# Transposing normalised rows by DMA transfers instead of TensorE, and reordering one chunk's bias rows

## The edit

The transposes of `x1b` leave TensorE, and the copies into `x1T` leave ScalarE. SyncE issues one transposing DMA transfer for each of the 16 tiles, SBUF to SBUF, each after the one before has landed and after the last merge tile of its half. The transposed tiles take no PSUM bank any more, and in the plan the step stands at slot 13 instead of 14, with its weight of 2 gone. Apart from that, the transposition and the moves of chunk 2's bias rows are put in the plan after the third V tile of chunk 2 instead of behind the keys of chunk 3; attention on chunk 2 is still let go after those keys.

```diff
     def gate_rows(c):
         take("gT", c)
         put("gT", c)
         P.ended("gT", c)
-        done.add(("R", c))
...
         for g in range(3):
             yield from u_tile(2, g)
             yield from v_tile(2, g + 1)
+            if g == 1:
+                gate_rows(2)
         yield from u_tile(2, 3)
...
         yield from kq(3, (1, 0))
-        gate_rows(2)
-        yield 2
+        done.add(("R", 2))
         yield from u_tile(3, 2)
...
-        defer(9, lambda: gate_rows(3))
+        defer(9, lambda: (gate_rows(3), done.add(("R", 3))))
...
     def o_tr(t):
-        take("tr", t)
         put("tr", t)
-        P.ended("tr", t)
...
-                  (12, lambda t: put("oD", t)), (14, o_tr))
+                  (12, lambda t: put("oD", t)), (13, o_tr))
...
                     fn(t0 + tl)
-                    if fn is o_tr:
-                        n += 2.0
...
# TensorE
-            elif k == "tr":
-                t, = a
-                take_bank(st)
-                e.wait_ge(x1b_out, nth["oD", t] + 1)
-                pT = ps[bank[st]][:, :].bitcast(BF16)
-                for dt in range(8):
-                    i = eng.transpose(pT[:, dt * 128:(dt + 1) * 128], x1b[t % 2][:, dt * 128:(dt + 1) * 128], identb[:])
-                i.then_inc(tile_done, 1)
...
-                    e.wait_ge(tr_out, nth["tr", half * 8 + 4 * c + 3] + 1)
+                    e.wait_ge(x1T_in, 16 * (half * 8 + 4 * c + 4))
...
# ScalarE
                 if t >= 2:
-                    e.wait_ge(tile_done, tile_no["tr", t - 2] + 1)
+                    e.wait_ge(x1T_in, 16 * (t - 1))
                 act(x1b[t % 2][:, :], row[t % 4][:, :], AF.Copy).then_inc(x1b_out, 1)
-            elif k == "tr":
-                t, = a
-                tl = t % 8
-                tile_ready("tr", t)
-                src = ps[bank[st]][:, :].bitcast(BF16).rearrange("p (a b) -> p a b", b=128)
-                act(x1T[t // 8][:, :, tl * 128:(tl + 1) * 128], src, AF.Copy).then_inc(tr_out, 1)
...
# SyncE
+            elif k == "tr":
+                t, = a
+                tl = t % 8
+                e.wait_ge(x1b_out, nth["oD", t] + 1)
+                if t > 0:
+                    e.wait_ge(x1T_in, 16 * t)
+                e.wait_ge(tile_done, tile_no["yp", t // 8, 7, 1] + 1)
+                eng.dma_start_transpose(out=x1T[t // 8][:, :, tl * 128:(tl + 1) * 128], in_=x1b[t % 2][:, :]).then_inc(x1T_in, 16)
```

More of the change, by code:

```diff
@@ L608, in build_program @@
     out_done = [sem(f"out_done{i}") for i in range(4)]
+    x1T_in = sem("x1T_in")
     wda_in = [sem(f"wda_in{i}") for i in range(6)]
@@ L614, in build_program @@
     c_spread, kmeaned, v_out, u_out, uh_out, pl_out = (sem(n) for n in ("c_spread", "kmeaned", "v_out", "u_out", "uh_out", "pl_out"))
-    bT_out, expd, tanhd, normed_row, x1b_out, tr_out = (sem(n) for n in ("bT_out", "expd", "tanhd", "normed_row", "x1b_out", "tr_out"))
+    bT_out, expd, tanhd, normed_row, x1b_out = (sem(n) for n in ("bT_out", "expd", "tanhd", "normed_row", "x1b_out"))
     conv0, gelud, rooted = sem("conv0"), sem("gelud"), sem("rooted")
@@ L652, in released @@
             return res_out, nth[("oR",) + a] + 1
-        if k == "tr":
-            return tr_out, nth[tile] + 1
         if k == "fa":
```

## What the kernel has to compute

```python
z = x @ w_in                                   # q, k, v (8 heads of 64), pool 512, gates 2 x 1024
gate = einsum('bhsd,bhnd->bhsn', q, mean_of_each_256_key_block(k))   # block scores
sel  = top_k(past blocks by gate, 3)           # each query: own block (causal) + 3 past blocks
y_attn = softmax(q . k over own and chosen blocks) @ v
y_pool = multiscale_pool(u_pool)
mix = (sigmoid(g_a) * (y_attn @ w_a) + sigmoid(g_p) * (y_pool @ w_p)) @ w_out
x1  = layer_norm(ALPHA * x + mix)              # normalised rows
a   = causal_depthwise_conv3(x1 @ w_ffn_gate)  # 1024 -> 2816
out = layer_norm(ALPHA * x1 + (gelu(a) * (x1 @ w_ffn_up)) @ w_ffn_down)
```

## Baseline

| | |
|---|---|
| time, median of 3 runs (lowest to highest) | 984.4 us (980.49 to 1101.81) |
| time of the profiled execution | 980.48 us |
| its span, slowest core (all cores) | 978.9 us (972.1 to 978.9) |
| busy share: TensorE, VectorE, ScalarE, GpSimd | 95%, 60%, 47%, 23% |
| chain that ended last, by engine | PE 80%, DMA 6%, DVE 4%, issue 4%, SPq 2% |
| TensorE's longest waits for one thing | xT transfers 14.8 us, `q<-bT` 11.3 us |
| DMA, from issue to landing | `out<-row` 256 KB 2.0 us; `x1s<-row` 512 KB 2.9 us; `wgu` 512 KB 6.2 us |

### One profiled run, no edit

The page is one execution under the profiler, slowest core; times in us unless marked ns, Lnnn a source line. Parts: engine busy times, 40 slices in busy tenths (PEclk is TensorE's granted clock), DMA queues, the critical chain, the costliest instruction groups (busy, mean ns, idle before and its releaser), DMA issues.

```text
span 978.9 us, 15852 instructions; the slowest of 8 cores (972.1 to 978.9 us)
## 1 busy us (share of the span) xinstructions
PE 929.7 (95%) x5014; PEld 474.2 (48%) x5014; DVE 585.9 (60%) x1055; ACT 458.8 (47%) x839; POOL 227.7 (23%) x233
## 2 busy tenths in 40 slices
PE   3998998699999999999999999999999999999997
PEld 1444554466666664444444444444444444444443
DVE  6838766364533332566368788763777666664766
ACT  2255677467777762244544565661003555554000
POOL 5624645112111122254413323220000000000000
PEclk9999999799999999999999999999999999999999
DMA  8972100322211139565366664599334645450221
GB/s 132 187 128 55 54 3 24 72 49 53 49 33 34 33 74 196 139 179 136 113 124 151 134 136 90 99 215 168 108 108 129 103 70 84 69 86 1 96 99 65
DMA packets 30960, 94.87 MB, mean 97 GB/s; under 512 B 4880, under 2 KB 8336, under 8 KB 30240
## 3 DMA queue, kind: packets, MB, share of 16 engines
q0 software_dynamic: 12688, 52.70, 32.3%
q1 hardware_dynamic: 18192, 41.17, 13.2%
HBM read 125.11 MB, written 16.78 MB: 145 GB/s over the span
## 4 chain that ended last, share of the span: by engine, by line
PE 80%; DMA 6%; DVE 4%; issue 4%; SPq 2%; POOL 2%; ACT 1%; DVEq 0%; ACTq 0%; POOLq 0%
PE ps L704 79%; DMA wout<-wout 3%; SPq L1449 2%; DMA xT<-xT 2%; DMA q<-hst 1%; POOL P L1328 1%; DVE t L1071 1%; DMA q<-bT 1%; PE ps L872 1%; DVE cbuf L1074 1%; DVE hT L1071 1%; ACT cbuf L912 0%; DVE row L1074 0%; DVE PT L1071 0%; DVE nt L1190 0%
## 5 line engine op out<-in xcount | busy, mean ns | idle before, releaser
L704 PE MATMUL ps<-x1T,wgu 128*128 128x512 bf16 x1408 | 311.2, 379 | 4.6 <-DVE hT L1071 4.2
L704 PEld LDWEIGHTS ps<-x1T,wgu 128*128 128x128 bf16 x1408 | 136.9, 98 | 172.2 <-issue 9.4
L1074 DVE SCALAR_TENSOR_TENSOR cbuf<-abuf,small,cbuf 128x512 f32<-128x512 f32 x176 | 145.5, 827 | 99.3 <-ACT cbuf L912 89.0
L912 ACT ACTIVATE PT<-ps 128x512 bf16<-128x512 f32 (+1 forms) x288 | 154.2, 572 | 95.5 <-PE ps L704 92.8
L704 PE MATMUL ps<-xT,wm 128*128 128x512 bf16 x512 | 126.2, 379 | 0.0
L704 PE MATMUL ps<-q,k 72*128 72x256 bf16 x576 | 107.7, 268 | 14.5 <-DMA q<-bT 11.3
L704 PE MATMUL ps<-PT,Vp 128*128 128x256 bf16 (+1 forms) x584 | 106.2, 265 | 5.5 <-DVE PT L1071 5.4
L912 ACT ACTIVATE abuf<-ps 128x512 f32<-128x512 f32 x88 | 52.4, 596 | 109.7 <-PE ps L704 106.4
L1325 POOL DMA_DIRECT2D wgu<-wgu x44 | 24.0, 546 | 292.0 <-PE ps L704 291.8
L704 PEld LDWEIGHTS ps<-q,k 72*128 72x128 bf16 x576 | 55.7, 98 | 61.8 <-issue 17.7
L1328 POOL TENSOR_TENSOR mix<-m,m 128x512 bf16<-128x512 f32 x32 | 41.6, 1300 | 178.2 <-DVE m L1074 178.2
(11 more groups left out here) (111 smaller groups left out, 1042.2 us busy)
## 6 DMA issues: line engine op xcount, KB each, us to landing
wgu<-wgu POOLq DMA_DIRECT2D x44, 512.0 KB, 6.2
wm<-wm POOLq DMA_DIRECT2D x16, 768.0 KB, 7.1
xres<-x SPq DMA_DIRECT2D x16, 512.0 KB, 5.8
x1s<-row SPq DMA_DIRECT2D x16, 512.0 KB, 2.9
row<-x1s SPq DMA_DIRECT2D x16, 512.0 KB, 4.6
out<-row SPq DMA_DIRECT2D x32, 256.0 KB, 2.0
wda<-wd POOLq DMA_DIRECT2D x5, 512.0 KB, 7.6
wdb<-wd POOLq DMA_DIRECT2D x3, 768.0 KB, 20.4
```

Source lines behind the costliest of these rows:

```text
L704: return eng.matmul(out, lhsT, rhs, start=start, stop=stop)
L912: return eng.activation(out=out, in_=in_, func=func, bias=bias, scale=scale)
L1074: return eng.scalar_tensor_tensor(out=out, in0=in0, scalar=scalar, in1=in1, op0=op0, op1=op1)
```

## Forecast, written ahead of the run

TensorE, busy for 95% of the span, was taken to bound the kernel. The terms -13 (pause), +3 (new waits), -7.2 (transposes) and +1 (FFN's start) gave -16 us, hence 967 us, range 957 to 986.

## Timing with the edit

Change in run time: -1.4%.

The changed kernel takes 968.73 us (median; 965.48 to 970.62), the kernel before 982.77 us beside it (980.49 to 984.4); the ratio is 0.9856, 95% interval 0.9809 to 0.9903. Runs that took over 1.5% more than the fastest of their kernel are left out of every time from here on: one of the kernel before (1101.81 us) and one of each of the first two experiments (1052.25 and 1011.13 us). The ratios are not the quotients of the medians given. The profiled execution took 970.62 us.

The account below looks back on a forecast made before the run.

Parts of the forecast that it names:

- The end of the wait and of the slow matmuls behind it, -13 us: Start of third chunk's attention: bias moves ahead of the keys return nearly all of 11.3 us waiting plus 1.7 us slowness.
- A new wait for VectorE's choice of blocks, 2 us, and 1 us of small waits: Before the moved transposition TensorE waits 2 us for VectorE; small waits that the pause hid take 1 us.
- Eight transposes in 0.45 us, sixteen groups, -7.2 us: Transposes of x1b: sixteen groups of 0.45 us leave TensorE, all in stretches it bounds, returning 7.2 us.
- The start of the FFN, +1 us: FFN's start: 256 KB transfers fit between tiles even at three times a plain one's 2.0 us; 1 us added.
- The slow case of the prediction: First half's eight chained transfers at some 12 us each end near 503 us, FFN ready at 463; kernel about 1003 us.

Follow-up runs that it names:

- the first two experiments: Kernel before with only the bias part of the change: 974.91 us, ratio 0.9906; changed kernel with the bias part undone, transfers only: 977.1 us, ratio 0.9949.

## Looking back

### Why the prediction was right

The main cause is the order of SyncE's queue. The moves of the third chunk's bias rows stood behind key moves whose data was not ready, and TensorE waited 10.3 to 12.5 us for them on every core. The bias part of the change alone took the kernel from 982.31 to 974.91 us (ratio 0.9906); reordering nothing but SyncE's list gave 971.71 us (0.9871), with that wait gone. The transposing transfers alone gave 977.1 us (0.9949), and the two parts multiply to 0.9855, against the measured 0.9856. The prediction was 967 us in a range of 957 to 986, from a sum of -16 us (from 984.4 us that sum gives 968); the times moved by 14.0 us, from 982.77 to 968.73.

- *The end of the wait and of the slow matmuls behind it, -13 us.* Right. With only SyncE's order changed, the stretch from the first to the last score fell from 304.5 to 292.0 us, 12.5 us. In the kernel before, the granted clock was 0.50 around that pause on every core and stayed there for 3.0 to 5.6 us after it (the prediction took 3.4), so the pause cost its own 10.3 to 12.5 us and 1.5 to 2.8 us of slow matmuls.
- *A new wait for VectorE's choice of blocks, 2 us, and 1 us of small waits.* The wait was 1.95 us on every core. The small waits came to 0.1 us: TensorE's wait for masked scores rose from 5.4 to 6.5 us, and one of 1.0 us for ScalarE's scores was gone. What the term left out is the clock: on four of the eight cores of the changed kernel 3.4 us at half the granted clock begin near the new wait, and 3.4 us of work at half speed is 1.7 us more. With the transposition early and the transposes left on TensorE the stretch takes 296.2 us, with the reordered queue 292.0. Of these 4.2 us only 0.9 are there at full clock (292.9 us on the two cores of the changed kernel whose clock did not fall, 292.0 on six cores with the reordered queue). The rest is lower clock: 1.7 us near the new wait, on seven of eight cores, and on five cores a stretch that begins near 55 us, ahead of everything that was moved.
- *Eight transposes in 0.45 us, sixteen groups, -7.2 us.* The mechanism was right and the size was not. The first eight returned 3.8 us (118.0 to 114.2 us from the last score to the first FFN copy), as they should. The second eight, also 3.6 us of TensorE's work, returned only 1.2 us (189.3 to 188.1 us for the first half's FFN), since TensorE's wait for `hT`, by which VectorE frees a PSUM bank, grew from 4.2 to 6.7 us (medians over the cores). The step that failed is the claim that TensorE alone bounds that stretch. On two cores a stretch at half the granted clock cost TensorE 1.7 us there; one wait of 1.6 us was missing on them instead (5.1 and 5.3 us of waits in all), and the stretch took 188.1 us as on the others. VectorE is busy for 76% of it (98.3 of the 130 us from 470 us on), unevenly, with FFN and output projection in one queue. The transfers are not what held the stretch up: with the second half's transposing transfers left out, it still took 187.8 us. The same matmuls took 194 us when the rotation of banks was stepped on by one at each transposing step, and 193.6 us with the step's old weight in the plan. So the order of tiles and banks there is worth up to 6 us.

  The traces narrow down where the missing 2.4 us went: ScalarE's copies of FFN tiles out of PSUM came up to 3.2 us after the tile's last matmul before the change and up to 6.6 us after it (40.0 and about 69 us in all over 44 tiles, on the six cores with every matmul on record). Ahead of the late ones ScalarE's list had the normalisation of a row, for which it stood idle until VectorE's statistics came, up to 3.8 us before and 6.1 us after. That an order in a queue is the cause here too is likely but not shown: no run changed ScalarE's order alone, and with the rotation stepped on the waits were longest (10.8 us) though the copies were less late (4.8 us at most).
- *The start of the FFN, +1 us.* It cost nothing, but by less than the argument had it. A transposing transfer of 256 KB was taken to fit at three times the 2.0 us of a plain one; it took 3.0 to 11.9 us, median 6.5. The chain of eight ended 4.3 us before the FFN's first matmul, with the first half's last `x1b` cast standing 12.0 us ahead of the FFN's first copy instead of 9.0, as the plan gives that step no weight any more. With the weight put back it stood 8.1 us ahead, and the chain ended only 1.1 to 1.4 us before that matmul. The slow case of the prediction, 12 us for each transfer and 1003 us in all, was met by two of the first eight (11.9 and 11.5 us), not by all.

The prediction's terms come to -10 for the bias rows, -7.2 for the transposes and +1 for the FFN's start; the stages gave -8.7, -5.0 and 0, which is -13.7 us. That the total came so close is in part luck: the 1 us that was not needed offsets some of the 3.5 us by which the two gains fell short.

### What to carry to other kernels

When an engine waits for a transfer, look at what its issuing queue was doing: here a transfer that was ready at 159.5 us stood behind one whose data came at 162.4 us, and an exchange of the two on that queue alone removed the wait. Moving the producing step earlier on the busiest engine removed it too, but brought a new pause of 1.95 us there (296.2 us for the stretch against 292.0; the intervals of the two ratios, 0.9871 and 0.9906, overlap). Work taken off the busiest engine came back in full in the one stage (3.8 us) and by a third in the other (1.2 of 3.6 us), where its waits for VectorE took up the rest: read stage by stage which wait grows, and price the return by stage. The reordered queue together with the transfers would by the measured ratios come to 0.9871 x 0.9949 = 0.982, an estimate; it was not run.

### What the runs showed of the hardware that was not expected

- A transposing transfer from SBUF to SBUF is dear in packets: 16 of them added 16,896 packets, all under 512 bytes (21,776 against 4,880), 1,056 for each 256 KB. SyncE spent 1.29 us (median) to issue one, up to 5.99 us, and 0.33 us for most plain ones. They landed after 6.5 us (median; 3.0 at the least), while plain transfers of twice the bytes, 512 KB, in the same stages landed after 3.3 us (2.9 at the least). The Trainium skill, in "Advanced Engine Details and Errata", section "X-Bar Transpose (TRN2)", says that transpose DMAs are as fast as regular ones; this trace does not agree, and the measurement decides. No run here has such a transfer without others beside it.
- A short pause can cost about as much again: after 1.95 us without work TensorE's granted clock stood at 0.50 for 3.4 us, on four cores and not on the four others of the same run. Cores without it went through the first stage in 292.9 to 295.8 us, cores with it in 295.9 to 296.4; two of the former and all of the latter also had a stretch at the lower clock near the stage's beginning.
- Passing over one PSUM bank at eight steps of the FFN's stretch made 188.1 us into 194.0, with TensorE's work unchanged.
- VectorE's instructions on `cbuf` take 0.75 us (median), but in the second output projection, on the two cores looked at of each kernel, one took 2.65 us in seven of GpSimd's eight additions of 2.3 to 2.7 us to `row`, before and after the change alike, and ended 0.5 us after the addition. Minimum, median and maximum, in ns, in the kernel before and after:

```profile
L1074 DVE SCALAR_TENSOR_TENSOR cbuf<-abuf,small,cbuf x88: 742/751/2654, 480.5 to 666.8; 128x512 f32<-128x512 f32 x88
...
L1055 DVE SCALAR_TENSOR_TENSOR cbuf<-abuf,small,cbuf x176: 739/751/2653, 473.6 to 886.2; 128x512 f32<-128x512 f32 x176
```
